# Two partitions 64 apart take turns in reading rows of the second expert table

### Which function is being tuned?

```python
def peer_ffn(xn, w_query, sub_keys_1, sub_keys_2, expert_u, expert_v):
    ...
    v1, i1 = lax.top_k(s1, PEER_TOPK)
    v2, i2 = lax.top_k(s2, PEER_TOPK)
    cand = (v1[..., :, None] + v2[..., None, :]).reshape(t, PEER_HEADS, PEER_TOPK * PEER_TOPK)
    sc, ci = lax.top_k(cand, PEER_TOPK)
    a = ci // PEER_TOPK
    bsel = ci % PEER_TOPK
    idx = jnp.take_along_axis(i1, a, axis=-1) * N_KEYS + jnp.take_along_axis(i2, bsel, axis=-1)
    gate = jax.nn.softmax(sc.astype(jnp.float32), axis=-1).astype(xn.dtype)
    def block(args):
        xb, ib, gb = args
        u = jnp.take(expert_u, ib, axis=0)
        act = jax.nn.gelu(jnp.einsum('td,thkd->thk', xb, u), approximate=False)
        vv = jnp.take(expert_v, ib, axis=0)
        return jnp.einsum('thk,thkd->td', gb * act, vv)
```

### Which lines change?

A row that just one of partitions p and p+64 is to read in a column can be read by either. The two now take turns from column to column. TensorE swaps indices and marks between the two (`partner`, the identity turned by 64). VectorE computes who has a row alone (`one_of_two`), counts the turns with a scan, and sets `come` (the row comes to this partition), `go` (it is given away) and `stay`. A partition that gives its row away gets an index out of range. The mixed coefficients are split into those that stay and those that go, and TensorE adds them up again, the latter turned by 64 (`even_out`). ScalarE copies that sum. SIDE, set once for each partition from its number (bit 6 against bit 0), says who begins.

```diff
+                def swap_unused(g):
+                    pe.wait_ge(unused_known, g + 1)
+                    partners(g, unused).then_inc(partner_known, 1)
+
+                def even_out(g):
+                    pe.wait_ge(parted, g + 1)
+                    nc.tensor.matmul(ps[:, SPREAD_BANKS[g], :], ident, spread[:, g, :, :].rearrange("p k t -> p (k t)"),
+                                     start=True, stop=False, skip_group_check=True)
+                    nc.tensor.matmul(ps[:, SPREAD_BANKS[g], :], partner, going.rearrange("p k t -> p (k t)"),
+                                     start=False, stop=True, skip_group_check=True).then_inc(evened, 1)
...
                 main_part(0, True, False)
                 shared_part(0, False, True).then_inc(mixed, 1)
                 shared_part(1, True, False)
+                even_out(0)
                 count_sharers(2, False, True)
...
                         if g == 0 and k == HALF:
+                            swap_unused(1)
+                        if g == 0 and k == HALF + 2:
                             shared_part(2, False, False)
                             main_part(1, False, True).then_inc(mixed, 1)
+                        if g == 0 and k == HALF + 5:
+                            even_out(1)
...
-                    act.wait_ge(mixed, g + 1)
+                    act.wait_ge(evened, g + 1)
...
+                def share_with_partner(g):
+
+                    dve.wait_ge(partner_known, g + 2)
+                    chain(nc.vector.tensor_tensor(one_of_two, ps[:, PARTNER_BANKS[g], 0:TOPK], unused, ALU.not_equal))
+                    chain(nc.vector.tensor_scalar(flip, one_of_two, -2.0, 1.0, ALU.mult, ALU.add))
+                    chain(nc.vector.tensor_tensor_scan(turn, flip, one_of_two, 0.0, ALU.mult, ALU.add))
+                    chain(nc.vector.scalar_tensor_tensor(out=here, in0=turn, scalar=SIDE, in1=one_of_two,
+                                                         op0=ALU.is_equal, op1=ALU.mult))
+                    nc.vector.scalar_tensor_tensor(out=come, in0=unused, scalar=0.0, in1=here, op0=ALU.is_gt, op1=ALU.mult)
+                    chain(nc.vector.tensor_tensor(go, one_of_two, here, ALU.subtract))
+                    nc.vector.tensor_tensor(come, come, to_partner[:, g, :], ALU.mult)
+                    chain(nc.vector.scalar_tensor_tensor(out=go, in0=unused, scalar=0.0, in1=go, op0=ALU.is_equal, op1=ALU.mult))
+                    chain(nc.vector.scalar_tensor_tensor(out=own_index, in0=go, scalar=float(NK * NK), in1=own_index,
+                                                         op0=ALU.mult, op1=ALU.add))
+                    nc.vector.tensor_tensor(v_idx[:, g, :], own_index, come, ALU.add).then_inc(v_idx_ready, 1)
+                    nc.vector.tensor_scalar(stay, go, -1.0, 1.0, ALU.mult, ALU.add)
+
+                def part_spread(g):
+
+                    dve.wait_ge(mixed, g + 1)
+                    mixed_spread = ps[:, SPREAD_BANKS[g], :].rearrange("p (k t) -> p k t", t=OWN)
+                    nc.vector.tensor_tensor(spread[:, g, :, :], mixed_spread,
+                                            stay.unsqueeze(2).broadcast_to([P, TOPK, OWN]), ALU.mult)
+                    nc.vector.tensor_tensor(going, mixed_spread, go.unsqueeze(2).broadcast_to([P, TOPK, OWN]), ALU.mult)\
+                        .then_inc(parted, 1)
...
-                    chain(nc.vector.scalar_tensor_tensor(out=unused, in0=kept, scalar=0.0, in1=beyond[:, g, :],
-                                                         op0=ALU.is_equal, op1=ALU.mult))
-                    nc.vector.tensor_tensor(v_idx[:, g, :], unused, idx[:, g, :], ALU.add).then_inc(v_idx_ready, 1)
+                    nc.vector.scalar_tensor_tensor(out=unused, in0=kept, scalar=0.0, in1=beyond[:, g, :],
+                                                   op0=ALU.is_equal, op1=ALU.mult).then_inc(unused_known, 1)
...
+                    dve.wait_ge(unused_known, g + 1)
+                    nc.vector.tensor_tensor(own_index, unused, idx_f[:, g, :], ALU.add)
+                    share_with_partner(g)
                     for i in lists:
                         give_shares(i)
...
+                choose_sides()
                 find_shares(0)
...
+                know_partners()
                 look_beyond(0)
...
                 weigh(0)
-                for k in range(1, 12):
+                for k in range(1, 6):
+                    dot(1, k)
+                part_spread(0)
+                for k in range(6, 12):
                     dot(1, k)
...
                 weigh(1)
+                part_spread(1)
```

More of the change, by code:

```diff
@@ L54 @@
 COUNT_BANK = 6
+PARTNER_BANKS = (7, 5)
 SPREAD_BANKS = (5, 7)
@@ L86, in hybrid_layer @@
         x_own = sb("x_own", [P, BLOCK])
-        ident = sb("ident", [P, P])[:, :]
+        ident_twice = sb("ident_twice", [P, P + P // 2])
+        ident, partner = ident_twice[:, 0:P], ident_twice[:, P // 2:]
         place = sb("place", [P, T])
@@ L118, in hybrid_layer @@
         SQ, MS, ROOT, INV, TMP, WARM, EPS_COL, TOKEN_AHEAD = (col(16 + i) for i in range(8))
+        SIDE = col(24)
         area = x_nat[:, :, :].rearrange("p a d -> p (a d)")
@@ L144, in hybrid_layer @@
         beyond = pairs(TOPK)
+        match_rows = match.rearrange("p s k a -> p (s k) a")
+        to_partner = match_rows[:, 0:2, :]
+        one_of_two, flip, turn, here, come, go, stay, own_index = (match_rows[:, 2 + i, :] for i in range(8))
+        going = G[:, 2 * BLOCK:3 * BLOCK].rearrange("p (k t) -> p k t", t=OWN)
         per_share = lambda: after_window(SHARES * TOPK).rearrange("p (r k) -> p r k", k=TOPK)
@@ L203, in hybrid_layer @@
             sem("spots_known"), sem("counted"), sem("beyond_ready"), sem("apart_ready"))
+        unused_known, partner_known, parted, evened = (
+            sem("unused_known"), sem("partner_known"), sem("parted"), sem("evened"))
         y_sum_done, y_root_done, out_ready = (
@@ L265, in _ @@
                                    pattern=[[-1, P]], channel_multiplier=1).then_inc(constants, 1)
+                pool.wait_ge(constants, 3)
+                nc.gpsimd.tensor_copy(ident_twice[:, P:], ident_twice[:, 0:P // 2]).then_inc(constants, 1)
                 pool.wait_ge(small_landed, 16)
@@ L524, in count_sharers, with partners @@
                     last.then_inc(counted, 1)
+                def partners(g, values):
+                    return nc.tensor.matmul(ps[:, PARTNER_BANKS[g], 0:values.shape[-1]], partner, values, start=True, stop=True)
+                def swap_unused(g):
[7 more added lines that the diff above has]
+                                     start=False, stop=True, skip_group_check=True).then_inc(evened, 1)
                 pe.wait_ge(names_copied, 8)
+                pe.wait_ge(constants, 4)
+                partners(0, idx_f[:, :, :].rearrange("p g k -> p (g k)")).then_inc(partner_known, 1)
                 count_sharers(0, True, True)
@@ L529, in _ @@
                 count_sharers(1, True, False)
+                swap_unused(0)
                 main_part(0, True, False)
@@ L932, in look_beyond, with choose_sides @@
                         .then_inc(beyond_ready, 1)
+                def choose_sides():
+                    dve.wait_ge(spots_known, 1)
+                    chain(nc.vector.tensor_copy(share_i[:, 0, 0:1], own_spot[:, 0:1]))
+                    chain(nc.vector.tensor_scalar(share_i[:, 1, 0:1], share_i[:, 0, 0:1], 6, None, ALU.logical_shift_right))
+                    nc.vector.tensor_scalar(share_i[:, 1, 0:1], share_i[:, 1, 0:1], 1, None, ALU.bitwise_and)
+                    chain(nc.vector.tensor_scalar(share_i[:, 2, 0:1], share_i[:, 0, 0:1], 1, None, ALU.bitwise_and))
+                    chain(nc.vector.tensor_copy(one_of_two[:, 0:1], share_i[:, 1, 0:1]))
+                    chain(nc.vector.tensor_copy(one_of_two[:, 1:2], share_i[:, 2, 0:1]))
+                    chain(nc.vector.tensor_tensor(SIDE, one_of_two[:, 0:1], one_of_two[:, 1:2], ALU.not_equal))
@@ new lines, in know_partners @@
+                def know_partners():
+                    dve.wait_ge(partner_known, 1)
+                    nc.vector.scalar_tensor_tensor(out=to_partner.rearrange("p g k -> p (g k)"),
+                                                   in0=ps[:, PARTNER_BANKS[0], 0:2 * TOPK], scalar=float(NK * NK),
+                                                   in1=idx_f[:, :, :].rearrange("p g k -> p (g k)"),
+                                                   op0=ALU.subtract, op1=ALU.subtract)
+                def share_with_partner(g):
[13 more added lines that the diff above has]
+                    nc.vector.tensor_scalar(stay, go, -1.0, 1.0, ALU.mult, ALU.add)
```

### Where does the old version spend its time?

How to read it: one execution, slowest core, us unless ns; L and a number is a source line. 1 busy time by engine, 2 the same in 40 slices (tenths; PEclk the granted TensorE clock), 3 DMA queues, 4 the chain that set the end, 5 groups by cost and what they waited for, 6 DMA issues and landing times.

```text
span 467.4 us, 4793 instructions; the slowest of 8 cores (459.9 to 467.4 us)
## 1 busy us (share of the span) xinstructions
PE 280.7 (60%) x1726; PEld 115.3 (25%) x1726; DVE 150.9 (32%) x313; ACT 57.0 (12%) x98; POOL 67.1 (14%) x75
## 2 busy tenths in 40 slices
PE   0499879666956566666657674374004754776564
PEld 0296344112822121100022233161001320110001
DVE  0323111000400000000020075779999999500001
ACT  2421210000001000200000003024041140010000
POOL 2100000000000000000000022235413244564000
PEclk9999899999975655555557569557757785897777
DMA  7999999999999999999999999999999999999981
GB/s 216 337 341 341 339 341 341 351 294 346 334 348 342 345 350 323 329 341 347 340 355 339 339 326 330 344 341 342 345 341 332 332 334 332 347 341 330 318 283 43
DMA packets 22639, 152.39 MB, mean 326 GB/s; under 512 B 3736, under 2 KB 3992, under 8 KB 4124
## 3 DMA queue, kind: packets, MB, share of 16 engines
q1 hardware_dynamic: 13104, 94.51, 59.6%
q0 software_dynamic: 9216, 57.12, 36.0%
q10 hardware_dynamic: 296, 0.45, 0.4%
HBM read 161.80 MB, written 0.26 MB: 347 GB/s over the span
## 4 chain that ended last, share of the span: by engine, by line
DMA 30%; SPq 29%; DVE 15%; issue 15%; PE 8%; ACT 2%; DVEq 1%; another core or an unknown queue 0%; POOLq 0%; ACTq 0%
SPq L252 29%; DMA ring<-weights 15%; DMA ring<-expert_v,v_idx 12%; DVE xnT L887 4%; PE ps L350 3%; DVE x_nat L895 3%; DMA x_nat<-x_window 3%; PE ps L315 2%; PE ps L340 1%; PE ps L543 1%; PE ps L491 1%; DVE x_nat L822 0%; DVE x_nat L834 0%; DVE x_nat L828 0%; ACT x_nat L567 0%
## 5 line engine op out<-in xcount | busy, mean ns | idle before, releaser
L315 PE MATMUL ps<-ring,xnT 128*32 128x256 f32 (+1 forms) x512 | 67.3, 553 | 32.1 <-DMA ring<-weights 32.1
L887 DVE SCALAR_TENSOR_TENSOR xnT<-ring,ps 128x2048 f32<-128x2048 f32 x32 | 71.2, 2282 | 0.2 <-DVE x_nat L878 0.2
L543 PE MATMUL ps<-ring,x_nat 128*32 128x512 f32 x256 | 44.5, 784 | 28.1 <-DMA ring<-expert_v,v_idx 26.7
L287 POOL DMA_INDIRECT ring<-expert_u,idx x32 | 30.1, 942 | 208.0 <-PE ps L315 152.1
L315 PEld LDWEIGHTS ps<-ring,xnT 128*32 128x32 f32 (+1 forms) x512 | 23.9, 139 | 75.3 <-issue 72.6
L443 PE MATMUL ps<-ring,mixT 128*32 128x512 f32 x128 | 31.0, 1057 | 17.5 <-DMA ring<-weights 15.9
L296 POOL DMA_INDIRECT ring<-expert_v,v_idx x32 | 31.6, 987 | 33.3 <-DVE xnT L887 22.5
L315 PE MATMUL ps<-ring,work 128*32 128x256 f32 x256 | 23.8, 519 | 15.4 <-DMA ring<-weights 15.3
L543 PEld LDWEIGHTS ps<-ring,x_nat 128*32 128x32 f32 x256 | 6.9, 122 | 65.5 <-issue 65.5
L521 PE MATMUL ps<-work,rows 128*128 128x512 f32 x8 | 5.4, 838 | 25.4 <-DVE x_nat L931 25.4
L985 DVE TENSOR_TENSOR work<-ps,g_final 128x512 f32<-128x512 f32 x1 | 0.7, 692 | 57.1 <-ACT work L666 57.1
(11 more groups left out here) (221 smaller groups left out, 264.9 us busy)
## 6 DMA issues: line engine op xcount, KB each, us to landing
ring<-weights SPq DMA_DIRECT2D x88, 1024.0 KB, 33.3
x_nat<-x_window SPq DMA_DIRECT2D x2, 1024.0 KB, 10.1
ring<-expert_u,idx POOLq DMA_INDIRECT x32, 21.4
ring<-expert_v,v_idx POOLq DMA_INDIRECT x32, 24.0
smalls<-small ACTq DMA_DIRECT2D x1, 297.5 KB, 8.6
out<-work SPq DMA_DIRECT2D x1, 128.0 KB, 1.8
out<-work ACTq DMA_DIRECT2D x1, 128.0 KB, 1.8
sxT<-gains ACTq DMA_DIRECT2D x1, 18.0 KB
```

Source lines behind the costliest of these rows:

```text
L287: pool.indirect_dma_start(ring[:, slot(n), :], None, expert_u, bass.IndirectOffsetOnAxis(ap=idx[:, g, k:k + 1], axis=0))\
L315: last = nc.tensor.matmul(ps[g * rows_of:(g + 1) * rows_of, bank, 0:width], lhs(k, g), w[:, kk * 1024 + g * width:kk * 1024 + (g + 1) * wi ...
L543: last = nc.tensor.matmul(ps[b * OWN:(b + 1) * OWN, 4, :], spread[:, g, k, :], v[:, b * BLOCK:(b + 1) * BLOCK], start=False, stop=g == 1 a ...
L887: nc.vector.scalar_tensor_tensor(out=products[k % 2], in0=u, scalar=1.0, in1=x_rep, op0=ALU.mult, op1=ALU.mult, accum_out=dots[:, g, k:k + ...
```

### How fast was the old version?

| | before |
|---|---|
| time, median of 3 | 471.25 us (468.97 to 472.0) |
| profiled execution | 468.92 us |
| its span, slowest core (6) | 467.4 us (cores: 459.9 to 467.4) |
| busy share | PE 60%, PEld 25%, DVE 32%, ACT 12%, POOL 14% |
| DMA | 152.39 MB, mean 326 GB/s; gathers 57.12 MB of it |
| chain that ended last | DMA 30%, SPq 29%, DVE 15%, issue 15%, PE 8% |
| granted TensorE clock, mean of each core | 0.707 to 0.756 |

### What happened to the run time?

Slower: a run takes 0.62% more time than it did.

Over 20 runs each, the changed kernel takes 471.51 us (470.04 to 474.78) and the kernel before 468.7 us (467.26 to 472.0): ratio 1.0062, 95% interval 1.0045 to 1.0079, so 2.9 us slower. In this larger set the kernel before has a median of 468.7 us; the 471.25 us above were three of these runs. The profiled execution of after took 474.78 us, its slowest core (4) 473.1 us. What follows reads core 6 (span 468.6 us), because the rows of before are of core 6.

The account below looks back on a forecast made before the run. It took the kernel's end to be bound by the second table's gathers, with DMA engines fully busy until 445 us. Evening the load saves 2.5 us and nothing is added behind the last gather: 471.25 - 2.5, about 468.7 us, range 465.3 to 471.8.

Parts of the forecast that it names:

- The queue still holds work when the list comes: Second table's gathers: the queue holds work when the late second list arrives, so the engines should not run dry.
- some 10 us of lateness: VectorE ahead of the second table's indices: added steps and product pairs issue the second list about 10 us later.
- the 24.0 us that a gather takes from issue to landing: Gather queue: 24.0 us from issue to landing, set against the list's lateness to claim the engines stay fed.
- The other side: Second list: TensorE and VectorE turns run long, queue drains 3 us or more, shared-engine pairs gain nothing; 474 us, chance 0.09.
- Evening the pairs: End of the second table's gathers: evening each pair removes somewhat under half of the 6.0 us idle part, 2.5 us.
- partitions 64 apart belong to different engines: DMA engines: assumed, so that evening each pair leaves only differences between pairs, eight values in place of sixteen.
- A TensorE round trip and ten steps: VectorE ahead of the second table's indices: ten or so 0.17 us steps and a round trip, some 4 us before each list.

### Why was the prediction wrong?

It said 468.7 us, 2.5 us faster than the 471.25 us it started from. The measured 471.51 us lies inside its range of 465.3 to 471.8 us, but by luck: the three runs that it started from read high. The kernel before is 468.7 us over 20 runs, so the change went the other way: 0.62% slower (0.45% to 0.79%).

**The main cause.** VectorE, which makes the index lists of the second table and whose dot products free the slots of its gathers, falls so far behind that the DMA queue runs dry. Counted from the first gather of the first table, the second list came 10.2 us later than before (mean of the cores), and the DMA engines, fully busy there before, idled for 4.9 us between 380 and 445 us, in an execution somewhat slower than most. What tips it is an order on ScalarE and TensorE: the routes and counts that VectorE needs before the last dot products stand behind the new evening out of the coefficients, which waits for VectorE in turn, and VectorE stands still for 3.67 us on core 6 (2.95 to 4.60 us on the eight cores). With the routes and counts put ahead of it and nothing else changed, the second list came 4.1 us earlier and the kernel took 466.9 us where the one before took 467.72 (ratio 0.999, 0.9971 to 1.0008): the whole loss was gone, 3.4 us by the two ratios, (1.0062 - 0.999) x 467.7.

**"The queue still holds work when the list comes": the step that failed.** It set some 10 us of lateness against the 24.0 us that a gather takes from issue to landing. The lateness came out as forecast, 10.2 us, in part by luck: the added steps cost less than thought, and the wait just named wasn't in the sum. What failed is the reserve. It was about 8 us and not 24: 6.0 and 6.3 us of lateness, with the counts ahead, cost nothing (ratios 0.999 and 1.0000). Delays alone, without anything of the change, show the same edge: some 7 us of useless VectorE work ahead of the first list (second list 8.0 us late) left the time as it was (ratio 1.0009, 0.998 to 1.0038), and 7 us more ahead of the second (14.7 us late) made it 1.38% slower (0.89% to 1.88%), 6.6 us, with the engines idle for 8.9 us in place of 1.8 us.

Two reasons show in the traces. A time to landing holds what a gather takes with nothing ahead of it: 5.5 us for one issued at 417.82 us on core 6 of the twice delayed kernel, where the engines' share had been 0.06. And a gather of the second table takes the slot that a dot product frees, so what VectorE loses also delays the gathers ahead of the list, while the engines drain the queue. The last gather of the first list took 21.1 us to land before and 6.4 us after the change (core 6), so the queue was already near empty when the second list was still to come. 21.1 - 5.5 = 15.6 us would be the reserve by this estimate; why it was only about 8 us isn't settled. One candidate, not tested: a landing tells of the engine with the most rows, and those with fewer run dry before it.

**The other side, that the queue drains for 3 us or more: right in kind.** The prediction named this as the strongest way to be wrong, at 474 us, and gave 0.09 to slower by over 1%; the loss of 0.62% is in kind this rival, in size between it and the forecast. Following what each engine's next instruction waits for, in order, would have shown that the copy on ScalarE, the routes, the counts and `look_beyond(1)` form one chain behind the split.

**Evening the pairs takes 2.5 us of a tail of 6.0 us: too large, and its base too.** The 6.0 us were one core's; the mean of the cores was 5.4 us. With the counts ahead, moving the rows shortened the idle part after 445 us from 4.8 to 3.4 us (one execution each, mean of the cores, and shorter on each of the eight). So the mechanism works, for about 1.4 us there, of which 0.6 us was lost again between 380 and 445 us (idle 0.5 against 1.1 us). Of the time itself, moving the rows changed nothing measurable: 466.9 against 467.55 us (ratios 0.999 and 1.0000, each uncertain by 0.2%), and nothing in the slower order (1.0062 and 1.0062). What it is worth lies between nothing and about 2 us; more can't be said. That partitions 64 apart belong to different engines was assumed. The Trainium skill states it for a 1 MiB transfer to 128 partitions ("DMA: Bandwidth & Descriptors", section "The descriptor swizzle": engine = 8 x (partition >> 6) + ((partition >> 2) & 7)). The trace doesn't name engines; the shorter tail agrees with it.

**A TensorE round trip and ten steps cost some 4 us ahead of each list: somewhat less, and free.** Counted from the first gather of the first table, the additions put the first list 3.1 us later (mean of the cores, a part of it from the steps that set SIDE). With the counts ahead, the same machinery without moving rows took 467.55 us against 467.72: it costs nothing while the queue lasts.

**What stays open.** Why the reserve was about 8 us, as said. How much of the loss each microsecond of lateness makes can be told only roughly: 10.2 us cost 2.9 us and 14.7 us cost 6.6 us, but the second figure comes from another chip, where the kernel before took 475.3 us and was not traced.

### What carries over to other kernels?

Before an engine's late step is called hidden behind a queue, ask whether the same engine also feeds the queue: then what it loses stops the transfers ahead of the late one too. A time to landing from the old profile is no reserve; here it was 24.0 us and the queue covered about 8. Delaying the kernel before on purpose measures the reserve directly. When a wait is moved to a later event, list what stands behind it in the order of that engine, and put what others need ahead of it. A load balance can gain at most the idle part of the last stretch, taken from every core, and may need its cost kept off the path that feeds the queue.

### What did the runs show of the hardware?

A queue of gathers hides lateness with an edge: some 7 us of delay cost nothing (ratio 1.0009), 14 us cost 6.6 us (ratio 1.0138). Near the edge the engines don't stop together: the mean share was 0.70 to 0.84 for 20 us on core 6 of the changed kernel, not 1 and then 0, as if engines with fewer rows to read ran dry first (not tested). A gather of 128 rows issued to idle engines took 5.5 us to land.

The granted clock moves a step that others wait for by some 2 us, and differently on cores that do the same. In the changed kernel the eight matmuls of the counts took 5.77 us on core 6, with a granted clock of 0.50 (the 1.2 GHz level) in their first 3 us, after 7.16 us without work for TensorE. With the counts ahead they followed 3.35 us without work, and took 3.67 us at 1.00 (2.4 GHz) on core 6 but 6.5 us on three others (clock 0.53 on core 2 from 382 to 388 us).

Skipped rows are no fewer packets: 64 gathers of 128 rows show 9216 packets on core 6, 144 each, though they moved 57.12 MB in place of 64 x 1.05 = 67.1 MB. The Trainium skill ("DMA: Bandwidth & Descriptors", "The descriptor swizzle") gives 9 read and 9 write descriptors for each of 16 engines in one 1 MiB transfer to 128 partitions; 16 x 9 = 144 agrees, if the profile counts a read and its write as one packet.
